# Partial sums of three products added on VectorE in the first phase, with the latent transposes and one tile pair later in the order

**Trace summary.** The page is one execution under the profiler, slowest core; times in us unless marked ns, Lnnn a source line. Parts: engine busy times, 40 slices in busy tenths (PEclk is TensorE's granted clock), DMA queues, the critical chain, the costliest instruction groups (busy, mean ns, idle before and its releaser), DMA issues.

```text
span 2380.4 us, 28768 instructions
## 1 busy us (share of the span) xinstructions
PE 2354.7 (99%) x11224; PEld 1967.4 (83%) x11224; DVE 1466.6 (62%) x1997; ACT 1144.0 (48%) x1477; POOL 87.1 (4%) x121
## 2 busy tenths in 40 slices
PE   9999999999999999999999999999999999999999
PEld 5788898988889988888888888888788788888777
DVE  7887765554546455776756675566765555456674
ACT  4344454544445554443444445554545555455453
POOL 0000100000000000000000100000200000000010
PEclk9999999999999999999999999999999999999999
DMA  9986543555554457887655555455665554555565
GB/s 397 397 300 208 183 146 120 176 172 187 192 167 141 139 178 256 289 289 246 216 192 190 180 175 162 163 164 185 223 213 189 167 177 164 186 162 174 185 219 179
DMA packets 131241, 478.98 MB, mean 201 GB/s; under 512 B 15281, under 2 KB 15537, under 8 KB 125985
## 3 DMA queue, kind: packets, MB, share of 16 engines
q1 hardware_dynamic: 126080, 458.41, 57.6%
q0 software_dynamic: 3728, 17.76, 2.0%
q10 hardware_dynamic: 1298, 0.97, 0.1%
HBM read 470.80 MB, written 6.29 MB: 200 GB/s over the span
## 4 chain that ended last, share of the span: by engine, by line
PE 89%; DVE 5%; ACT 2%; DMA 2%; issue 1%; SPq 0%; DVEq 0%; ACTq 0%
PE G L843 25%; PE G L845 25%; PE G L844 25%; PE A L854 4%; DMA ada<-in_weights 2%; DVE wlo L1474 2%; PE A L843 2%; PE A L845 2%; PE A L844 2%; PE A L925 1%; PE A L905 1%; PE G L839 1%; ACT whi L1130 1%; PE A L998 1%; DVE CP L1788 1%
## 5 line engine op out<-in xcount | busy, mean ns | idle before, releaser
L1474 DVE TENSOR_TENSOR wlo<-raw,whi 128x1024 fp32r<-128x1024 f32 (+3 forms) x781 | 923.2, 1186 | 701.5 <-ACT whi L1130 699.3
L1130 ACT ACTIVATE whi<-raw 128x1024 fp32r<-128x1024 f32 (+3 forms) x781 | 799.8, 1025 | 827.1 <-PE G L845 746.9
L843 PE MATMUL G<-whi,XH 128*128 128x512 f32 (+3 forms) x2804 | 1083.4, 386 | 11.6 <-DVE wlo L1474 9.4
L845 PE MATMUL G<-whi,XL 128*128 128x512 f32 (+3 forms) x2804 | 1068.0, 381 | 0.0
L844 PE MATMUL G<-wlo,XH 128*128 128x512 f32 (+3 forms) x2804 | 1067.0, 381 | 0.0
L843 PEld LDWEIGHTS G<-whi,XH 128*128 128x128 f32 x2804 | 527.4, 188 | 108.6 <-DVE wlo L1474 13.4
L845 PEld LDWEIGHTS G<-whi,XL 128*128 128x128 f32 x2804 | 527.1, 188 | 95.1
L844 PEld LDWEIGHTS G<-wlo,XH 128*128 128x128 f32 x2804 | 527.6, 188 | 90.7 <-issue 0.2
L1488 DVE CUSTOM_DVE_ANT_0 ada<-ada,dil 128x2048 f32<-128x2048 f32 x32 | 75.1, 2347 | 5.7 <-DMA ada<-in_weights 5.7
L843 PE MATMUL A<-whi,XH 128*128 128x512 f32 x192 | 77.3, 403 | 1.2 <-DVE wlo L1474 1.2
L845 PE MATMUL A<-whi,XL 128*128 128x512 f32 x192 | 74.8, 389 | 0.0
(11 more groups left out here) (232 smaller groups left out, 1555.0 us busy)
## 6 DMA issues: line engine op xcount, KB each, us to landing
raw<-in_weights SPq DMA_DIRECT2D x724, 512.0 KB, 3.8
ada<-in_weights SPq DMA_DIRECT2D x32, 1024.0 KB, 11.2
raw<-in_weights SPq DMA_DIRECT2D x80, 384.0 KB, 3.1
raw<-in_weights SPq DMA_DIRECT2D x16, 288.0 KB, 2.9
spill<-nat POOLq DMA_DIRECT2D x8, 512.0 KB, 5.5
CP<-spill POOLq DMA_DIRECT2D x8, 512.0 KB, 6.2
raw<-in_weights SPq DMA_DIRECT2D x8, 336.0 KB, 3.0
FT<-in_xT SPq DMA_DIRECT2D x4, 512.0 KB, 5.7
```

Of the source, the lines that this page charges most:

```text
L843: pe.matmul(acc, xh[:, k, half], wh, start=(k == start), stop=False)
L845: ins = pe.matmul(acc, xl[:, k, half], wh, start=False, stop=(k == end - 1))
L1130: ac.activation(whi[r % NSPL][:, 0:2 * cols], raw[o.home[n]][:, 0:2 * cols], ACT.Copy).then_inc(hi_done, 1)
L1474: ve.tensor_tensor(wlo[r % NSPL][:, 0:2 * cols], raw[o.home[n]][:, 0:2 * cols], whi[r % NSPL][:, 0:2 * cols].bitcast(F32), ALU.subtract).t ...
```

**Starting point.**

- time, median of 3 runs: 2380.11 us (2379.62 to 2381.27)
- profiled execution: 2381.72 us, span 2380.4 us
- TensorE (PE) busy: 2354.7 us, 99% of the span
- VectorE (DVE) busy: 1466.6 us, 62%
- ScalarE (ACT) busy: 1144.0 us, 48%
- low half of a block, L1474, 781 times: mean 1.186 us
- high half of a block, L1130, 781 times: mean 1.025 us
- granted TensorE clock: 0.998 of full speed

**Reference program.**

```python
mod = silu(c) @ w_ada + b_ada
shift, scale, gate = split(mod, 3)
h = rms_norm(x, g_pre) * (1.0 + scale) + shift        # (256, 2048)
proj = h @ w_in                                       # (256, 20032)
q_mla, kv_a, z_mla, qkv_dil, z_dil, gl_mla, gl_dil = split(proj, ...)
c_kv = rms_norm(kv_a[:, :512], g_kv)                  # the latent
k_pe = rotary(kv_a[:, 512:], positions)
kv = c_kv @ w_kv_b
```

**Patch.**

`SPARED` and the `spare` places go. The third runs of products 3, 4 and 6 are added to `kept` by VectorE where they end, as for the other products; ScalarE's six copies and VectorE's six second adds go. `lat.2` stands behind block 93 instead of 92, and `open.6` behind block 50 instead of 46, ahead of `rot.2`.

```diff
--- before.py
+++ after.py
@@ -72,7 +72,6 @@
               *((n, k) for n in (4, 5, 6, 7, 8, 9, GATE0) for k in (2, 4, 6)),
               *((n, k) for n in STARTED for k in (8, 10)))
 SEGMENTS = {n: ((0, 2), (2, 8), (8, 12)) for n in PARTIAL}
-SPARED = (3, 4, 6)
 WHOLE = frozenset([*range(OPENING), 6, 9, 12, 15, 18, 21, 27])
 SOURCES = {"w_in": ("w_in", 0), "w_ada": ("w_ada", 0), "w_kv_b": ("w_kv_b", 0), "w_mla": ("w_mla_proj", 0),
            "w_dil": ("w_dil_proj", 0), "w_o": ("w_o", 0), "w_a": ("w_in_a_2", 0), "w_oa": ("w_out_a_2", 0),
@@ -181,7 +180,7 @@
 
 
 BEHIND = {
-    69: "d0q0.0", 70: "d0q0.1", 71: "d0k0.0", 72: "d0k0.1", 89: "lat.0", 92: "lat.1 kpe.0 d0q1.0 lat.2",
+    69: "d0q0.0", 70: "d0q0.1", 71: "d0k0.0", 72: "d0k0.1", 89: "lat.0", 92: "lat.1 kpe.0 d0q1.0", 93: "lat.2",
     95: "kpe.1 d0q1.1", 96: "kpe.2 d0k1.0", 98: "d0k1.1 d0q2.0", 100: "d0q2.1 d0k2.0", 102: "d0k2.1", 103: "sd.0",
     104: "dil0.0", 105: "sm.0 dil0.1", 107: "dil0.2", 108: "dil0.3", 109: "dil0.4", 110: "dil0.5 dil0.6",
     111: "dil0.7", 112: "dil0.8", 114: "m0q0.0", 115: "dil0.9 m0q0.1", 116: "dil0.10", 117: "dil0.11 dil0.12",
@@ -223,7 +222,7 @@
 
 AFTER = {
     9: "open.1 rst.1", 13: "open.2", 17: "open.3", 20: "rst.2", 22: "late.0", 24: "rot.0", 30: "rst.3", 40: "open.4",
-    42: "open.5", 46: "open.6", 48: "rot.1", 50: "rot.2", 52: "rot.3", 54: "rot.4", 64: "open.7",
+    42: "open.5", 48: "rot.1", 50: "open.6 rot.2", 52: "rot.3", 54: "rot.4", 64: "open.7",
     66: "p1.0", 304: "p2.0", 345: "r1.0", 346: "r1.1", 347: "r1.2", 348: "r1.3",
     352: "r1.4", 353: "r1.5", 354: "r1.6", 355: "r1.7", 384: "p2.1", 432: "rms.0 np0.0 np0.1",
     433: "nx0.0 nx0.1 np0.2", 531: "r2.0", 532: "r2.1", 538: "r2.2", 539: "r2.3", 540: "r2.4", 541: "r2.5",
@@ -566,7 +565,6 @@
     part = [kept[:, n] for n in range(len(PARTIAL))]
     raw += [part[PARTIAL.index(n)].rearrange("p h n -> p (h n)") for n in STARTED[-OPENING:]]
     sqx = dil[:, 0:4096].rearrange("p (k t) -> p k t", k=KT)
-    spare = {n: dil[:, x:x + 1024].rearrange("p (h n) -> p h n", h=2) for n, x in zip(SPARED, (1024, 7744, 2048))}
     cs = dil[:, 4096:6144]
     rst = dil[:, 6656:6912]
     ang = dil[:, 6912:7200].rearrange("p (h f) -> p h f", h=2)
@@ -1236,13 +1234,13 @@
         def move_part(name):
 
             g, n = int(name[1]), int(name[3:])
-            if g == 1 or (g == 2 and n not in spare):
+            if g:
                 return
             for hf in range(2):
                 product_done(name, hf)
                 bank = use[name][hf][0]
-                dst = part[PARTIAL.index(n)][:, hf, :] if g == 0 else spare[n][:, hf, :]
-                if g == 0 and hf == 0 and n in STARTED[-OPENING:]:
+                dst = part[PARTIAL.index(n)][:, hf, :]
+                if hf == 0 and n in STARTED[-OPENING:]:
                     ac.wait_ge(slot_done, OPENING)
                 ac.activation(dst, P[bank][:, :], ACT.Copy).then_inc(moved[bank], 1)
 
@@ -1541,7 +1539,7 @@
 
         def move_part(name):
             g, n = int(name[1]), int(name[3:])
-            if g == 0 or (g == 2 and n in spare):
+            if g == 0:
                 return
             e = part[PARTIAL.index(n)]
             for hf in range(2):
@@ -1554,18 +1552,12 @@
         def move_with_part(name, dst, n):
 
             for hf in range(2):
-                bank, nth = use[f"p{1 if n in spare else 2}_{n}"][hf]
+                bank, nth = use[f"p2_{n}"][hf]
                 ve.wait_ge(moved[bank], nth)
                 product_done(name, hf)
                 bank = use[name][hf][0]
-                ins = ve.tensor_tensor(dst[:, hf, :], P[bank][:, :], part[PARTIAL.index(n)][:, hf, :], ALU.add)
-                if n in spare:
-                    bank, nth = use[f"p2_{n}"][hf]
-                    ve.wait_ge(moved[bank], nth)
-                    ve.wait_ge(vector_step, own(ins))
-                    bank = use[name][hf][0]
-                    ins = ve.tensor_tensor(dst[:, hf, :], dst[:, hf, :], spare[n][:, hf, :], ALU.add)
-                ins.then_inc(moved[bank], 1)
+                ve.tensor_tensor(dst[:, hf, :], P[bank][:, :], part[PARTIAL.index(n)][:, hf, :],
+                                 ALU.add).then_inc(moved[bank], 1)
 
         def move(name):
             if name[0] == "p" and name[2] == "_":
```

**Forecast.** TensorE, busy 99% of the span, was taken to bound the kernel, with only its waits to win; 3.4 + 0.3 + 0.9 + 0.5 - 1.7 gave 3.4 us won of 2380.1, so 2376.7 us, range 2374.3 to 2379.8.

**After the run.** New time over old: 0.9985, so close to no change.

| | before | after |
|---|---|---|
| time, median of 20 runs each | 2380.89 us (2379.19 to 2383.19) | 2377.44 us (2375.65 to 2378.87) |
| ratio | | 0.9985, 95% interval 0.9979 to 0.9991 |
| profiled execution, span | 2381.72 us, 2380.4 us | 2375.65 us, 2374.3 us |

The change saves 3.45 us, 0.15%. The first lines of the page after show that no engine's work changed much: ScalarE is busy 3.3 us less than before, VectorE 1.7 us less and TensorE 3.4 us less, of 2375 us. TensorE does the same matmuls. What it is busy less can be put down to its clock: the profile of before has two stretches of 3.4 us at half speed, near 58 and 2218 us, that of after has none, and each adds 1.7 us of busy time (an estimate: half of its length).

A forecast was written before the change was run, and what follows sets the result against it.

The forecast's parts named there:

- What bounds: Whole kernel: TensorE is busy 99% of the span, so only its waits, here for VectorE, can be won back.
- The chain at the latent: Latent transposes and d0q2 block: 4.1 us off a VectorE chain 3.6 us late, 3.4 us of TensorE waits gone.
- The price of an add: VectorE's moved adds, estimated by the second adds at 0.69 us each; 1.4 us of adds ahead of the early low half.
- The 0.3 us wait at d0q2's end: TensorE's wait at the end of d0q2: expected gone, 0.3 us won.
- The early wait: TensorE's wait after the tile pair held ScalarE 3.7 us for a modulation reduction: expected gone, 0.9 us won.
- The new wait: Behind the reduction at 170 us: VectorE's next low half at 177.6, wanted about 176.0; about 1.5 us of new wait.
- The four other moved adds: Moved adds outside d0q1's third run: they find VectorE busy for 24 of 30 us, with room.
- the way to lose: From 165 to 200 us: six adds, 4.1 us, make VectorE's splits late, new waits of 5 us; about 2382 us.
- The restarts: Slower TensorE restart behind each wait: about 0.2 us each, credited as 0.5 us won in the sum.

**Why the prediction was right.**

The kernel takes 3.45 us less, 2377.44 us against 2380.89 (ratio 0.9985, interval 0.9979 to 0.9991). The main cause is at the latent, near 270 us of the span: TensorE waited there 1.92 us for VectorE's norm of the latent and 1.70 us for a low half, and waits 0.26 us now. In the profile the stretch from 203 us to the first 768-column block is 4.25 us shorter, and the stretch ahead of it, from 158 to 203 us, is 0.46 us longer.

- **What bounds.** The prediction said that TensorE bounds the kernel and only its waits for VectorE can be won. Confirmed: VectorE's busy time hardly changed (1466.6 to 1464.9 us), and TensorE's waits in the two stretches went from 4.88 to 1.68 us. The Trainium skill ("Perfetto Trace Analysis", section "Optimization Strategy") says to look for the gaps on the engine that one optimizes within a regime and to find what its dependencies wait for; the trace agrees here, where VectorE's share over the whole span, 62%, hid 17 busy us in 20 from 260 to 280 us, where the long waits were.
- **The chain at the latent.** The prediction put 2.8 us of second adds and 1.3 us of the latent's subtraction against a chain that was 3.6 us late, and expected 3.4 us of waits gone. 3.36 us went. The chain itself was shortened by less than 4.1 us: TensorE got the low half that it waited for at 275.08 us instead of 278.77, and 0.12 us of that lead was there at 203 us already, so the latent's part is 3.6 us. The adds and the subtraction gave more than was credited, but VectorE, with less to do, now stood idle 0.67 us for a high half from ScalarE, which the prediction did not count. That is more than the 0.26 us of wait that is left. With the adds moved but the transposes in the old place, the late stretch was 3.06 us shorter, with 1.08 us still waited at the transposes; with only the transposes moved, the two waits merged into one of 2.62 us. So the adds carry most of it (3.62 us of waits became 1.23), and the place of the transposes takes the rest; neither alone removes both waits.
- **The price of an add.** The prediction took the moved adds at the 0.69 us of the second adds. Measured: two in 1.28 us where they now stand, so the 1.4 us of the sum was 0.1 us too much. Where the second adds stood, each product's two adds and two second adds took 2.8 us from the first start to the next instruction, and the two adds alone 1.2 us: a second add was worth 0.8 us on the chain, not 0.69. The Trainium skill ("VectorE: DVE Perf Modes", section "The TRN2 errata — SBUF-src ops pay a fixed extra latency per instruction") gives (N + 151) / 0.96 ns for a float32 two-tensor add, 691 ns for 512 columns; the trace agrees for the second adds, which took 692 ns.
- **The 0.3 us wait at d0q2's end.** Said to go, and gone, with d0q2's own two second adds.
- **The early wait.** The prediction expected the 0.9 us wait, caused by a ScalarE held 3.7 us for a modulation reduction, to go when the pair stands four blocks later. It went: ScalarE's pair step starts without idle time.
- **The new wait.** Forecast as about 1.5 us, from 7.4 us of VectorE work ahead of one low half. Measured: that work took 7.1 us, from 168.33 us to 175.4, and the wait is 1.42 us. With the second rotary step put two blocks later and the third one block later the wait was gone and the kernel took 2375.84 us. With the pair alone moved and no adds it was 0.65 us, with the adds alone moved 0.82 us. So about half of it is the adds', half the pair's, and all of it is due to the pile at one place.
- **The four other moved adds.** Said to find room. From 182 to 256 us TensorE has no wait, before and after. That refutes the way to lose that the prediction named, splits late throughout the loaded stretch.
- **The restarts: a term set too small.** The prediction credited 0.5 us for the slower restart behind each removed wait. The waits of the two stretches fell by 3.20 us but the stretches by 3.79, so 0.59 us net is left over. The new early wait's restart of 0.2 us was counted apart in the sum, so about 0.8 us was to be credited for the waits that went. The rows show where it comes from. In the stream a matmul starts every 0.23 us and takes 0.39, so each overlaps the one before by 0.16 us; behind a wait this overlap is missing, and the first matmul takes 0.47 us, so that the next starts 0.30 us after it instead of 0.23. Together that is about 0.23 us for a wait. The eight transposes behind a wait took 1.09 us, and 0.87 us otherwise. That is why the traces show 3.8 us where the sum said 3.4. The medians say 3.45 us, with an interval of 2.1 to 5.0 us, and can't tell the two apart.

**What to carry to other kernels.**

When the bounding engine is busy 99% of the time, list its few waits one by one and, for each, add up what its supplier does without a pause between the last moment it was itself waiting and the delivery: that sum, in durations from the trace, gave the new waits to within 0.4 us here. Moving an add from a place where the supplier is late to one where it has idle time is worth about its length at the first, until another supplier is the late one, and costs nothing at the second, unless other work was moved to the same place; spread such pieces so that each delivery goes ahead of those that nobody waits for. Two late waits on one chain are not won by fixing the place of one: taking the transposes out of the way alone turned 1.92 and 1.70 us into 2.62 us.

**What the hardware showed beside it.**

The granted clock of TensorE fell from 2.4 to 1.2 GHz for 3.4 us at a time in five of the six profiles, each time around the end of a wait of TensorE. The windows view from 57 to 62 us, where TensorE starts again at about 57 us, of before (a wait of 1.96 us) and of the kernel with the adds alone (2.23 us):

```profile
57.00:62.00 5.00, 4.87 (x14) 0.66 1.02 416
```

```profile
57.00:62.00 5.00, 4.62 (x13) 0.66 1.02 416
```

And of the kernel after (1.29 us):

```profile
57.00:62.00 5.00, 5.00 (x19) 1.00 1.02 415
```

The other two kernels with the transposes or the pair alone moved waited 1.49 and 1.27 us there, and the one with the rotary steps later 1.83 us, all at full clock. The wait of 2.62 us at the latent, in the kernel with the transposes alone moved, was followed by such a stretch too; by the estimate above it cost 1.7 us, more than the 1.4 us that this kernel would have won there without it. The waits of 1.92 and 1.70 us of before near the same place were followed by none. So merging two waits into a longer one may cost more than the waits alone say. These are single profiles, and what else decides when the clock falls was not tried: before, the kernel with the pair alone and that with the rotary steps later also show a stretch of it near 2215 us that the other three don't, though TensorE waits 0.83 and then 1.79 us there in all six.
